# A three-layer transformer kernel: cumulative products over full rows, reciprocals as logarithm and exponent on ScalarE, and centring out of PSUM

### Which function is being tuned?

```python
# retention: o is linear in v; then a norm over the 256 columns of a head
o = einsum('bhce,bhef->bhcf', einsum('bhcd,bhed->bhce', qi, ki) * dmat, vi) + ...
mu  = mean(r, -1);  var = mean(square(r - mu), -1)
r   = (r - mu) * rsqrt(var + EPS) * gn_gain * silu(bg)
...
# stick-breaking: the weight of key j for query i needs the sum over the keys
# between them of log(1 - sigmoid(z)); the kernel makes these sums by products
# with a triangular and an all-ones matrix
...
# mLSTM
h = num / maximum(abs(den), exp(-m_t))[..., None]
hm = rms_norm(h, gain)
y_mlstm = sigmoid(mo) * hm
```

### What does the change do?

Five things are changed. (1) In the sums of the stick-breaking part every product uses 128 rows and 128 columns of the array, also those of the 16-row tile. (2) The reciprocal of the mLSTM denominator, and that of 1 + exp(-mo), are made on ScalarE as exp(-ln(x)). (3) In the mLSTM loop ScalarE takes the root of the first head pair at the start of step 5 and not at its end. (4) For the second head pair all eight groups of filling stand ahead of the sum of squares, and not four ahead and four behind. (5) In retention ScalarE alone copies V out of PSUM, first with a factor of -1/256 and a sum over each row, then again with that sum as bias; VectorE's half of the copies and its centring go.

```diff
--- before.py
+++ after.py
@@ -674,14 +674,29 @@
                 if n:
                     eng.wait_ge(turn_out[q].sem, n)
 
-        def turn_copy(eng, who, jobs, scale=1.0, between=None, base=6, first=0):
+        def centred_copy(act, d, job, q, base):
+
+            for rows, _, dst in job[1]:
+                for hh in range(2):
+                    src, x = ps[0:rows, base + q, 256 * hh:256 * hh + 256], dst[:, 256 * hh:256 * hh + 256]
+                    mean = d["sums"][0:rows, q, hh:hh + 1]
+                    acts.last(act)
+                    acts.by(act.activation(x, src, ACT.Identity, scale=-1 / 256, accum_out=mean))
+                    acts.last(act)
+                    ins = act.activation(x, src, ACT.Identity, bias=mean)
+            return ins
+
+        def turn_copy(eng, who, jobs, scale=1.0, between=None, base=6, first=0, centred=None):
             c = turn_count.setdefault(who, [0, 0])
             for n, (_, copies) in enumerate(jobs, first):
                 q = n % 2
                 c[q] += 1
                 if between:
                     between(n)
-                if (who == "act") != (q == 0):
+                if centred is not None and who == "act":
+                    eng.wait_ge(turn_done[q].sem, c[q])
+                    turn_out[q].by(centred_copy(eng, centred, jobs[n - first], q, base))
+                if centred is not None or (who == "act") != (q == 0):
                     continue
                 eng.wait_ge(turn_done[q].sem, c[q])
                 for a, (rows, bank_cols, dst) in enumerate(copies):
@@ -1153,7 +1168,7 @@
             V, G = cut(5 * 512, t=5), cut(4 * T1, b=4)
             cos, sin, decay, rt = cut(T1), cut(T1), cut(2 * T1, b=2), cut(T1)
             q1, k1 = cut(2 * T1, b=2), cut(2 * T1, b=2)
-            sq, t, sums, rot = cut(2 * T1, b=2), cut(2 * T1, b=2), cut(10, t=5), cut(P)
+            sq, t, sums, rot = cut(2 * T1, b=2), cut(2 * T1, b=2), cut(4, q=2), cut(P)
             sd = Cut(YW + KB * T1, Yf)(T1)
             return dict(qk=((q, k), (q1, k1)), vT=(vT0, vT1), AT=AT, V=V, G=G, cos=cos, sin=sin, decay=decay, rt=rt,
                         sq=sq, t=t, sums=sums, rot=rot, sd=sd)
@@ -1230,8 +1245,6 @@
 
             hh, b = i // 2, i % 2
             bank = R_OUT + 2 * b
-            if i == 0:
-                pe.wait_ge(sig["ret_center"].sem, 5 * g + 5)
             if b == 0:
                 pe.wait_ge(sig["ret_a"].sem, 12 * g + 6 * hh + 6)
             if 4 * g + i >= 2:
@@ -1355,7 +1368,7 @@
                 a = EXTRA["decay"][0] + 2 * T1
                 act.dma_start(d["decay"].rearrange("p b t -> p (b t)"), extra[:, a:a + 2 * T1])\
                    .then_inc(tables_landed.sem, 16)
-            turn_copy(act, "act", v_jobs(d["vT"][g], d["V"], T1, 4), between=lambda n: fill(2), base=0)
+            turn_copy(act, "act", v_jobs(d["vT"][g], d["V"], T1, 4), between=lambda n: fill(2), base=0, centred=d)
             fill(4)
             for n in range(12):
                 fill(2)
@@ -1379,19 +1392,6 @@
                 ret_silu(act, d, 1)
             ret_hi(act, d, g, 1)
 
-        def ret_center(v, d, t):
-
-            R = min(P, T1 - P * t)
-            rows = d["V"][0:R, t].rearrange("p (a c) -> p a c", a=2)
-            dve.by(v.tensor_reduce(d["sums"][0:R, t], rows, AX_X, ALU.add))
-            dve.last(v)
-            dve.by(v.tensor_scalar(d["sums"][0:R, t], d["sums"][0:R, t], -1 / 256, None, ALU.mult))
-            dve.last(v)
-            for hh in range(2):
-                x = d["V"][0:R, t, 256 * hh:256 * hh + 256]
-                ins = v.tensor_scalar(x, x, d["sums"][0:R, t, hh:hh + 1], None, ALU.add)
-            sig["ret_center"].by(ins)
-
         def ret_a(v, d, g, n):
             hh, s, c0, c1 = RET_PIECES[n]
             v.wait_ge(sig["ret_s"].sem, 12 * g + n + 1)
@@ -1437,7 +1437,7 @@
 
         def ret_dve(v, g, fill):
             d = ret_views()
-            turn_copy(v, "dve", v_jobs(d["vT"][g], d["V"], T1, 4), between=lambda n: fill(2), base=0)
+            turn_copy(v, "dve", v_jobs(d["vT"][g], d["V"], T1, 4), between=lambda n: fill(2), base=0, centred=d)
             fill(4)
             turned_all(v, "dve")
             if g:
@@ -1445,8 +1445,6 @@
             for n in range(12):
                 ret_a(v, d, g, n)
                 fill(2)
-                if 1 <= n <= 5:
-                    ret_center(v, d, n - 1)
             ret_sum(v, d, g, 0)
             fill(2)
             ret_norm(v, d, g, 0)
@@ -1567,13 +1565,11 @@
                 pe.wait_ge(sig["l_sums"].sem, 2 * b + x)
             for hh in range(2):
                 for s, c0, c1, at in STEP_PARTS[x]:
-                    R = KEYTILE[s][1]
-
                     def add(tri, s2, lo):
-                        rows, a = KEYTILE[s2][1], L_AT[s2] - P * s2
-                        return pe.matmul(ps[0:R, bank + hh, at + lo - c0:at + c1 - c0], d[tri][0:rows, 0:R],
-                                         d["L"][0:rows, hh, a + lo:a + c1], start=False, stop=True,
-                                         skip_group_check=True)
+
+                        a = L_AT[s2] - P * s2
+                        return pe.matmul(ps[:, bank + hh, at + lo - c0:at + c1 - c0], d[tri], d["L"][:, hh, a + lo:a + c1],
+                                         start=False, stop=True, skip_group_check=True)
 
                     mm = add("ntri", s, c0)
                     for s2 in ((s + 1, s + 2) if x == 0 else (s + 1,)):
@@ -1943,6 +1939,11 @@
                 if n == 2 and part:
                     act.wait_ge(acc_free[(WOVEN + 1) % 4], (WOVEN + 1) // 4 + 1)
                     sig["mo_exp"].by(act.activation(d["mo"], d["mo"], ACT.Exp, scale=-1.0))
+                if n == 6 and part:
+                    sig["mo_den"].take(act, "act")
+                    acts.by(act.activation(d["mo"], d["mo"], ACT.Ln))
+                    acts.last(act)
+                    sig["mo_done"].by(act.activation(d["mo"], d["mo"], ACT.Exp, scale=-1.0))
 
             pairs_act(act, fox_cases(d), fox_pairs(d), DSA_STEPS, between)
 
@@ -1979,10 +1980,7 @@
                                                            op0=ALU.mult, op1=ALU.mult))
                 if n == 4:
                     sig["mo_exp"].take(v, "dve")
-                    dve.by(v.tensor_scalar(d["mo"], d["mo"], CAP, 1.0, ALU.min, ALU.add))
-                if n == 5:
-                    dve.last(v)
-                    dve.by(v.reciprocal(d["mo"], d["mo"]))
+                    sig["mo_den"].by(v.tensor_scalar(d["mo"], d["mo"], CAP, 1.0, ALU.min, ALU.add))
 
             pairs_dve(v, fox_cases(d), fox_pairs(d), DSA_STEPS, fox_fill(fill), between)
 
@@ -2060,6 +2058,10 @@
             sig["m_w"].by(ins)
 
         def mlstm_square(act, d, b):
+            act.wait_ge(sig["m_den"].sem, b + 1)
+            acts.by(act.activation(d["dn"], d["dn"], ACT.Ln))
+            acts.last(act)
+            sig["m_rd"].by(act.activation(d["dn"], d["dn"], ACT.Exp, scale=-1.0))
             act.wait_ge(sig["m_h"].sem, b + 1)
             sig["m_sq"].by(act.activation(d["sq"], d["h"], ACT.Square))
 
@@ -2087,6 +2089,8 @@
             mlstm_w(act, d, 0)
             items = swa_items(d)
             for n in range(8):
+                if n == 5:
+                    mlstm_root(act, d, 0)
                 if n < 7:
                     mlstm_w(act, d, n + 1)
                 if n >= 2 and n - 2 < 5:
@@ -2096,8 +2100,6 @@
                 fill(8)
                 if n >= 3:
                     hn_root(act, n - 3, d["s_rs"], 1, 2, n - 3 < 4)
-                if n == 5:
-                    mlstm_root(act, d, 0)
                 if n == 6:
                     mlstm_hi(act, d, 0)
 
@@ -2128,13 +2130,12 @@
                 v.wait_ge(sig["m_lo"].sem, b)
             dve.by(v.scalar_tensor_tensor(out=d["dn"], in0=den, scalar=-1.0, in1=d["E"][:, b], op0=ALU.mult, op1=ALU.max))
             dve.last(v)
-            dve.by(v.tensor_tensor(d["dn"], den, d["dn"], ALU.max))
-            dve.last(v)
-            dve.by(v.reciprocal(d["dn"], d["dn"]))
-            dve.last(v)
+            sig["m_den"].by(v.tensor_tensor(d["dn"], den, d["dn"], ALU.max))
+            v.wait_ge(sig["m_rd"].sem, b + 1)
             sig["m_h"].by(v.tensor_tensor(d["h"], ps[:, O_AT, :], d["dn"], ALU.mult))
 
         def mlstm_y(v, d, b):
+            v.wait_ge(sig["mo_done"].sem, 1)
             v.wait_ge(sig["m_std"].sem, b + 1)
             dve.by(v.scalar_tensor_tensor(out=d["h"], in0=d["h"], scalar=param("mh", b), in1=d["dn"], op0=ALU.mult,
                                           op1=ALU.mult))
@@ -2206,9 +2207,8 @@
             d = b2_views()
             pe.wait_ge(sig["hn_std"].sem, 9)
             turn_pe(pe, swa_turns(d), base=2)
-            fill(4)
+            fill(8)
             mlstm_sum(pe, d, 1)
-            fill(4)
             turned_all(pe, "pe")
             tables_flip(pe, 1, d["flip"], d["hank"])
             fill(8)
```

(2 more changed lines are left out.)

### Where does the old version spend its time?

The page is one execution under the profiler, slowest core; times in us unless marked ns, Lnnn a source line. Parts: engine busy times, 40 slices in busy tenths (PEclk is TensorE's granted clock), DMA queues, the critical chain, the costliest instruction groups (busy, mean ns, idle before and its releaser), DMA issues.

```text
span 2553.1 us, 37943 instructions
## 1 busy us (share of the span) xinstructions
PE 2477.5 (97%) x15346; PEld 2117.7 (83%) x15346; DVE 1118.9 (44%) x1729; ACT 849.9 (33%) x1257; POOL 916.7 (36%) x382
## 2 busy tenths in 40 slices
PE   6999998999999999999999999999888999999999
PEld 6887887999999998777988988766556888888887
DVE  3894555464442522222672525444366334522222
ACT  3323312432222334444332223443344333322222
POOL 3321123344444442111354444432223554444443
PEclk9999999999999999999999999999999999999999
DMA  4110112222222231100232222311111322322222
GB/s 163 67 67 34 52 67 75 69 97 91 90 83 99 91 108 38 50 34 18 83 101 97 99 99 82 119 67 50 50 66 66 113 102 99 99 99 99 98 85 97
DMA packets 33996, 208.23 MB, mean 82 GB/s; under 512 B 3770, under 2 KB 7124, under 8 KB 9816
## 3 DMA queue, kind: packets, MB, share of 16 engines
q1 hardware_dynamic: 29552, 202.00, 23.1%
q10 hardware_dynamic: 4328, 4.54, 0.6%
HBM read 204.40 MB, written 2.12 MB: 81 GB/s over the span
## 4 chain that ended last, share of the span: by engine, by line
issue 61%; POOL 22%; PE 15%; POOLq 0%; DMA 0%; ACT 0%; ACTq 0%; DVE 0%; DVEq 0%
POOL wl L2407 22%; PE ps L371 13%; PE ps L308 1%; PE ps L324 1%; DMA arena<-in_extra 0%; POOLq L2406 0%; POOLq L2411 0%; DMA scratch<-arena 0%; PE ps L748 0%; ACT Hh L487 0%; ACT arena L492 0%; ACTq L713 0%; ACT wh L409 0%; PE ps L467 0%; ACTq L714 0%
## 5 line engine op out<-in xcount | busy, mean ns | idle before, releaser
L2407 POOL TENSOR_TENSOR wl<-raw,wh 128x1024 fp32r<-128x1024 f32 x376 | 916.4, 2440 | 1619.8 <-ACT wh L409 1619.8
L409 ACT ACTIVATE wh<-raw 128x1024 fp32r<-128x1024 f32 x376 | 395.3, 1054 | 826.2 <-PE ps L371 513.4
L371 PE MATMUL ps<-Hl,wh 128*128 128x264 f32 (+2 forms) x1736 | 486.8, 329 | 0.0
L371 PE MATMUL ps<-Hh,wl 128*128 128x264 f32 (+2 forms) x1736 | 485.5, 328 | 0.0
L371 PE MATMUL ps<-Hh,wh 128*128 128x264 f32 (+2 forms) x1736 | 484.9, 328 | 0.0
L371 PEld LDWEIGHTS ps<-Hh,wh 128*128 128x128 f32 x1736 | 293.1, 188 | 31.7
L371 PEld LDWEIGHTS ps<-Hh,wl 128*128 128x128 f32 x1736 | 292.5, 189 | 30.1
L371 PEld LDWEIGHTS ps<-Hl,wh 128*128 128x128 f32 x1736 | 292.0, 188 | 30.1
L324 PE MATMUL ps<-Hh,wh 128*128 128x264 f32 (+1 forms) x1056 | 285.7, 335 | 3.1 <-DVE arena L343 2.8
L324 PE MATMUL ps<-Hl,wh 128*128 128x264 f32 (+1 forms) x1056 | 259.9, 310 | 0.0
L324 PE MATMUL ps<-Hh,wl 128*128 128x264 f32 (+1 forms) x1056 | 259.7, 310 | 0.0
(11 more groups left out here) (254 smaller groups left out, 2945.4 us busy)
## 6 DMA issues: line engine op xcount, KB each, us to landing
raw<-in_w_all SPq DMA_DIRECT2D x188, 1024.0 KB, 4.8
X<-in_xT SPq DMA_DIRECT2D x4, 528.0 KB, 9.5
arena<-scratch ACTq DMA_DIRECT2D x2, 1024.0 KB
arena<-in_extra ACTq DMA_DIRECT2D x2, 528.0 KB
out<-X SPq DMA_DIRECT2D x1, 1024.0 KB, 4.2
out<-X SPq DMA_DIRECT2D x4, 256.0 KB, 2.0
arena<-in_extra ACTq DMA_DIRECT2D x2, 264.0 KB
cst<-in_consts SPq DMA_DIRECT2D x1, 448.0 KB, 11.1
```

The source lines that it names most:

```text
L371: mm = pe.matmul(ps[:, 2 * j + h + bank, 0:c1 - c0], w[:, j, k, :], x[:, blk, c0:c1], start=(at == 0 and part == 0), stop=(at == len(ks) - ...
L409: act.activation(wh[:, j], raw[:, j // 2, :, P * (j % 2):P * (j % 2) + P], ACT.Copy).then_inc(hi_split, 1)
L2407: pool.tensor_tensor(wl[:, j], raw[:, j // 2, :, P * (j % 2):P * (j % 2) + P], wh[:, j].bitcast(F32), ALU.subtract).then_inc(split_ready[j ...
```

### What were the times without the change?

| what | value |
|---|---|
| median of 3 runs | 2550.03 us (2548.16 to 2561.47) |
| profiled execution: own time | 2555.02 us |
| profiled execution: span | 2553.1 us |
| TensorE matmul busy | 2477.5 us, 97% |
| TensorE weight load busy | 2117.7 us, 83% |
| VectorE busy | 1118.9 us, 44% |
| ScalarE busy | 849.9 us, 33% |
| GpSimd busy | 916.7 us, 36% |
| mean granted TensorE clock | 0.991 of full |

### Faster or slower?

Run time went down by 1.3%.

The changed kernel takes 2519.86 us (median of 4 runs, 2517.28 to 2523.49) against 2552.63 us (4 runs, 2548.16 to 2561.47) on the same chip: ratio 0.9872, 95% interval 0.9854 to 0.9889, that is 32.8 us less. The profiled executions' spans are 2515.5 us and 2553.1 us; the profiled one of the changed kernel is the fastest of its four.

What follows compares the result with a forecast made beforehand. TensorE was taken to bound the kernel, its matmuls busy for 97% of the span. Gains of 15.5 + 6 + 2.5 + 1 = 25 us gave 2525 us, with a range of 2513 to 2539.

Steps and rivals of the forecast that it cites:

- all four terms of the sum: Predicted gains: 15.5 us in mLSTM, 6 us in stick sums, 2.5 us in retention, 1 us for the output gate's reciprocal.
- The term of 15.5 us for mLSTM: In mLSTM, nearly all TensorE waits for root and squares go, with the low clock behind: 12.3 + 4.7 - 1.5 us.
- 1.5 us kept back: In mLSTM, the part of the waits and low-clock loss expected to be left: 1.5 us.
- The two windows of low clock that were counted: In mLSTM after the long waits, granted clock 0.57 and 0.58 over 5.1 and 6.0 us, losing 4.7 us.
- The reciprocal's estimate: mLSTM reciprocal of 512 columns: 3.35 us on VectorE, estimated 1.4 us as logarithm and exponent on ScalarE.
- The strongest case for a slower kernel: Loads cost 3 us, late ScalarE stops TensorE 8 us in retention, early root limits mLSTM's gain to 5 us: about 2560 us.
- The term of 6 us for the stick sums: In the stick sums, 128-row products let the array run on without changing shape: about 6 us gained, between -3 and 10.
- the feared cost of 3 us: In the stick sums, longer full-row weight loads would cost 3 us, part of the way to a slower kernel.
- The term of 2.5 us for retention: In retention, about half of 7.2 us of waits for additions to X go; ScalarE may give 1 us back.
- The term of 1 us for the output gate's reciprocal: The output gate's reciprocal, said to be in TensorE's shadow, was to gain 1 us.

### Why was the prediction right, and which of its terms were too small?

The forecast was 2525 us, 25 us less, with a range of 2513 to 2539. The kernel took 2519.86 us, 32.8 us less than the kernel before beside it (2552.63 us). Direction and range held, but all four terms of the sum were too small, and three of the reasons behind them were wrong or only half right.

**The main cause is mLSTM, and there the order of work more than the faster reciprocal.** TensorE had waited 6.3 us for ScalarE's root and 6.0 us for the squares. All of that is gone, and between the same two products the stage went from 123.4 us to 104.7 us, 18.7 us less. Of these, 1.3 us are a different granted clock over the stage's first 10 us (0.70 before, 0.83 in the changed kernel), where neither kernel waits. With the slow reciprocal put back on VectorE and the new order kept the stage took 109.8 us (2523.5 us in all); with the old order put back and the reciprocal kept on ScalarE it took 115.0 us (2529.8 us). With nothing back but the late place of the root, TensorE waited 6.1 us for it again and the kernel took 2526.7 us. The two parts overlap: with that clock taken out, the order alone brings 13.6 us, the reciprocal alone about 7.1 us, and both together 17.4 us.

**The term of 15.5 us for mLSTM was about 2 us small.** It was 12.3 us of waits and 4.7 us of low clock behind them, less 1.5 us kept back. The 1.5 us weren't needed: of these waits none is left, and in the changed kernel the windows from 1791 to 1839 us show a clock of 1.00. The full 17.0 us stands against 17.4 us measured, or 17.1 us with two other kernels that have the same code there and took 106.3 us. The two windows of low clock that were counted, of 5.1 and 6.0 us, held all of it that cost anything behind these waits. Before, the clock was also low just ahead of them, at 0.80 and 0.78 in these windows of TensorE (busy, count, granted clock, DMA share, GB/s), but TensorE was idle there, waiting for the root and for the squares:

```profile
1824.00:1829.90 5.90, 0.00 (x1) 0.80 0.00 0
1856.00:1859.90 3.90, 0.00 (x0) 0.78 0.82 315
```

The Trainium skill, "TensorE: Matmul & The Clock Gate", on what is actually happening, says that the throttled state is the default and that activity releases it; the trace agrees: the clock fell during the wait of 4.4 us, was 0.50 over 1860 to 1865 us with TensorE busy again, and then 1.00.

**The reciprocal's estimate held.** I put 1.4 us for a logarithm and an exponent in place of 3.35 us; the operation behind them starts 2.06 us after the maximum began, against 4.11 us, so the chain is 2.05 us shorter.

**The early root did not hurt.** The strongest case for a slower kernel had ScalarE late for splits and weights behind it. In the changed kernel the root starts 1.75 us behind the start of the sum of squares and the wait is gone, with no new one.

**The term of 6 us for the stick sums measured 8.2 us.** The 24 matmul records of a head pair's first step took 4.25 us and now take 3.25 us, eight times over; the stage went from 224.2 to 216.0 us, and it took 216.0 us in every run with full rows. The reason given, that the array would run on without changing its shape, is right only for rows: with the contraction over all 128 rows but 16 output columns again the stage took 215.6 us, nothing lost. The wider products are not slower in sum: 96 short matmuls had 12.5 + 3.4 = 15.9 us of busy time and now have 14.3. The weight loads of a short product are longer (190 ns against 89 ns), but all loads of these sums were busy for 58.6 us against 60.1 us, so the feared cost of 3 us for them did not come. The Trainium skill, "TensorEngine Tiling (Array Packing)", key properties, says that changing the tiling mode drains TensorE. For rows the trace fits that, with 1.0 us a step, though no record shows a drain or a mode by itself; with 16 output columns nothing was lost.

**The term of 2.5 us for retention measured 5.6 us, and its reason was wrong.** Retention took 118.4 us before and 112.7 or 112.8 us in the five other kernels that have the change there; in the changed kernel's own profile it took 111.2 us, where 17 us of it ran at a granted clock of 1.00 instead of 0.90. I had expected about half of the waits for additions to X to go because VectorE had less to do, and ScalarE to give 1 us back. VectorE's load did not matter: with 1.35 us of row sums per tile put where the centring had stood the stage took 112.8 us, as without them, and the kernel 2519.5 us. What mattered was that the centring ran on instructions that GpSimd holds up: one on two columns took 2.0 to 2.2 us beside GpSimd's split of weights and 0.17 us otherwise, and with retention undone alone TensorE waited 3.9 us at one place and the stage was back at 118.4 us. The Trainium skill, "SBUF — State Buffer", on the two separate sides, says that a VectorE instruction in a two-port mode and GpSimd lock each other out for the length of an instruction; the trace fits that: with retention undone, a record of 2.21 us ended at 410.55 us and the split beside it at 410.52 us, though no record names the mode. ScalarE gave nothing back: no wait of TensorE on the copies of V appears. The 5.6 us are 3.4 us of waits for additions to X, 0.5 us of other waits of TensorE on VectorE in this part, and lower clock: 0.83 over 415 to 425 us before and 1.00 over the stretch after, 1.7 us (10 x 0.17).

**The term of 1 us for the output gate's reciprocal measured about 1.8 us, and the reciprocal was not in TensorE's shadow.** Before, VectorE's next operations queued behind its 6.54 us, and TensorE waited 1.76 us for the last of them:

```profile
1724.18 6.54 DVE L1985 RECIPROCAL arena<-arena 128x1024 f32<-128x1024 f32 x1
...
1731.45 0.28 DVE L879 TENSOR_TENSOR Yl<-ps,Yh 128x128 fp32r<-128x128 f32 x1
...
1731.88 0.88 PE L795 MATMUL ps<-arena 128*64 128x128 f32 x12 [1.76 <-DVE Yl L879]
```

In the changed kernel that wait is gone. The stage took 74.7 us before and 71.3 to 74.2 us in seven kernels with the same code there. That spread is clock: at the same granted clock over its first 20 us, 0.91, it took 74.7 us before, and 72.5 and 72.6 us in the changed kernel and one other, 2.1 or 2.2 us less. Of this, 0.4 us is a clock of 0.96 in the stage's last 10 us before, against 1.00, which leaves the 1.8 us of the wait. No run took this part alone.

**Together** the four measured sizes, 17.4 + 8.2 + 5.6 + 1.8 = 33.0 us, are close to the 32.8 us by which the median fell.

### What carries over to other kernels?

Where engines run fixed programs in order, look at a wait on another engine for when its input was ready, not only for how long the operation takes: moving one root ahead of unrelated work was worth 6.1 us of waits (6.9 us of the median), more than halving the reciprocal's chain in front of it, worth 3.2 us of waits (3.7 us of the median). Keep TensorE's row count the same through a run of short products if the surplus rows are zero. Before centring or scaling in SBUF on VectorE while GpSimd streams, look for records of the same instruction at two durations, and move those to ScalarE, which here centres out of PSUM; a centring on VectorE out of PSUM was not run.

### What did the runs show that I had not expected?

A VectorE instruction on two columns took 2.0 to 2.2 us instead of 0.17 us when GpSimd ran, while a row sum over 512 columns took 0.66 to 0.69 us in all of 20 records, most of them beside GpSimd.

The lower clock does not follow from a wait in one fixed way. A wait of 2.6 us for an eviction near 390 us stands in every trace; the granted clock over the 17 us around it was 0.90 before and in all six experiments, and 1.00 in the changed kernel's profile. That alone is 1.7 us (17 x 0.10), and it explains retention's 111.2 us there against 112.7 or 112.8 us elsewhere. Two profiles of kernels with the same code can so differ by some microseconds where no wait differs. Nor does it need a long wait: at the start of mLSTM it fell in all eight traces with TensorE busy and no wait above 0.7 us near it. Eight products over 4 rows of the array, 4.59 us of them, started at 1749.72 us before, and the stretch of low clock began during them or within 2 us behind them in each trace. No run tested whether they are its cause.

The chain ahead of the squares shrank by 2.05 us, yet the wait for the late root was 6.1 us with the fast reciprocal and 6.3 us with the slow one.
